# A 128x128 identity matmul added to each score step of the sliding-window layer, and two weight splits placed earlier among VectorE's SSD work

**Profile.** How to read it: one execution, slowest core, us unless ns; L and a number is a source line. 1 busy time by engine, 2 the same in 40 slices (tenths; PEclk the granted TensorE clock), 3 DMA queues, 4 the chain that set the end, 5 groups by cost and what they waited for, 6 DMA issues and landing times.

```text
span 2399.8 us, 30136 instructions
## 1 busy us (share of the span) xinstructions
PE 2196.4 (92%) x11655; PEld 1701.8 (71%) x11655; DVE 1559.8 (65%) x2593; ACT 890.2 (37%) x1898; POOL 475.7 (20%) x649
## 2 busy tenths in 40 slices
PE   2989989999998999999899989899989998989997
PEld 2767768777886667777677866576767786667676
DVE  6575776774386776657856477764855547776483
ACT  1434161524233662543325363423312436342321
POOL 1312131412014551202200012202420001130230
PEclk7999989999998999999999999999999999999998
DMA  7450546143473005330222212122222221122221
GB/s 241 131 158 18 132 124 165 19 140 89 100 178 83 2 1 139 94 110 1 70 88 71 77 36 71 53 71 70 71 70 88 70 77 36 59 64 71 71 70 53
DMA packets 224623, 200.12 MB, mean 83 GB/s; under 512 B 87939, under 2 KB 207587, under 8 KB 224227
## 3 DMA queue, kind: packets, MB, share of 16 engines
q1 hardware_dynamic: 212963, 156.26, 23.1%
q0 software_dynamic: 11520, 41.95, 5.8%
HBM read 195.04 MB, written 2.10 MB: 82 GB/s over the span
## 4 chain that ended last, share of the span: by engine, by line
PE 68%; DVE 15%; ACT 7%; POOL 4%; issue 3%; DMA 2%; SPq 0%; DVEq 0%; ACTq 0%; POOLq 0%
PE bank L547 17%; PE bank L548 16%; PE bank L549 16%; PE bank L686 5%; PE bank L700 2%; DMA mix<-in_ada_w 2%; DVE wring_parts L1665 2%; POOL h_parts L2535 2%; PE bank L852 1%; PE bank L984 1%; DVE bank L1793 1%; DVE whi_parts L1664 1%; POOL pt L2569 1%; ACT pr L1328 1%; DVE mix L1901 1%
## 5 line engine op out<-in xcount | busy, mean ns | idle before, releaser
L548 PE MATMUL bank<-h_parts,whi_parts 128*128 128x512 f32 x1216 | 485.8, 400 | 0.0
L1665 DVE TENSOR_TENSOR wring_parts<-wring,whi_parts 128x2048 fp32r<-128x2048 f32 (+1 forms) x124 | 285.4, 2301 | 4.3
L548 PEld LDWEIGHTS bank<-h_parts,whi_parts 128*128 128x128 f32 x1216 | 231.1, 190 | 54.6 <-issue 0.8
L1664 DVE CAST whi_parts<-wring 128x2048 fp32r<-128x2048 f32 (+1 forms) x124 | 153.5, 1238 | 145.0 <-PE bank L549 120.5
L548 PE MATMUL bank<-mix_parts,whi_parts 128*128 128x512 f32 x512 | 202.5, 396 | 0.0
L547 PE MATMUL bank<-vt_parts,whi_parts 128*128 128x512 f32 (+1 forms) x440 | 181.6, 413 | 4.9 <-DVE wring_parts L1665 4.9
L549 PE MATMUL bank<-vt_parts,wring_parts 128*128 128x512 f32 (+1 forms) x440 | 174.8, 397 | 0.0
L547 PE MATMUL bank<-pt_parts,whi_parts 128*128 128x512 f32 x368 | 151.9, 413 | 13.0 <-ACT kb L1231 5.3
L1793 DVE CUSTOM_DVE_ANT_0 bank<-bank,causal 128x256 f32<-128x256 f32 (+3 forms) x256 | 120.4, 512 | 65.9 <-PE bank L686 64.0
L2510 POOL DMA_DIRECT2D mix<-in_ada_w x80 | 63.9, 798 | 475.9 <-DVE mix L1901 469.4
L686 PE MATMUL bank<-kb,qb 64*128 64x128 f32 (+3 forms) x1024 | 143.4, 353 | 8.6 <-ACT pr L1274 5.7
(11 more groups left out here) (429 smaller groups left out, 4981.9 us busy)
## 6 DMA issues: line engine op xcount, KB each, us to landing
wring<-in_w_in SPq DMA_DIRECT2D x60, 1024.0 KB, 5.4
mix<-in_ada_w POOLq DMA_DIRECT2D x80, 512.0 KB, 4.8
wring<-in_w_out SPq DMA_DIRECT2D x16, 1024.0 KB, 5.2
wring<-in_mla_w_in SPq DMA_DIRECT2D x10, 1024.0 KB, 5.5
wring<-in_mla_w_out SPq DMA_DIRECT2D x8, 1024.0 KB, 5.0
wring<-in_swa_w_in SPq DMA_DIRECT2D x32, 256.0 KB, 4.6
wring<-in_nsa_w_in SPq DMA_DIRECT2D x32, 256.0 KB, 4.5
wring<-in_nsa_w_in SPq DMA_DIRECT2D x6, 1024.0 KB, 5.5
```

The source lines that it names most:

```text
L548: pe.matmul(bank, lh, rl, start=False, stop=False)
L1664: chain(dve.tensor_copy(high, whole))
L1665: dve.tensor_tensor(low, whole, high.bitcast(F32), ALU.subtract).then_inc(done, 1)
```

**Old kernel.**

- time, median of 3: 2404.04 us (2401.52 to 2406.33)
- profiled execution, its own time: 2401.52 us
- its span in the trace: 2399.8 us
- mean granted TensorE clock: 0.963
- TensorE busy: 2196.4 us (92%)
- VectorE busy: 1559.8 us (65%)
- ScalarE busy: 890.2 us (37%)
- GpSimd busy: 475.7 us (20%)
- chain that ended last: TensorE 68%, VectorE 15%, ScalarE 7%, GpSimd 4%

**Computes.**

```python
def banded_attention(q, k, v, window, block_q, sinks=None):   # 16 heads of 64, window 128, block_q 128
    ...
        s = jnp.einsum('bqkgd,bskd->bkgqs', qb, kb, preferred_element_type=jnp.float32) * scale
        ...
        s = jnp.where(mask, s, NEG_INF)
        if sinks is not None:
            sink = jnp.broadcast_to(sinks.astype(jnp.float32).reshape(KV, G)[None, :, :, None, None],
                                    s.shape[:-1] + (1,))
            p = jax.nn.softmax(jnp.concatenate([s, sink], axis=-1), axis=-1)[..., :-1]
        ...
        return jnp.einsum('bkgqs,bskd->bqkgd', p.astype(v.dtype), vb)

def ssd_mixer(xbc, dt_raw, conv_w, conv_b, dt_bias, a_log, d_skip):   # 8 heads
    ...
    a_cs = jnp.cumsum(jnp.moveaxis(dt * a, 2, -1), axis=-1)
    seg = a_cs[..., :, None] - a_cs[..., None, :]
    lmat = jnp.exp(jnp.where(causal, seg, -jnp.inf))
    cb = jnp.einsum('bclgn,bcsgn->bcgls', cm, bm)
    y_diag = jnp.einsum('bcgls,bcgrls,bcsgrp->bclgrp', cb, lmat, xdt)
    ...
```

**Patch.** In layer 1 each `score` step gets one more matmul, identity by identity in float32, into the first 128 columns of the second bank; the score matmul that follows starts those columns anew. In the SSD part of VectorE's program the two `prepare()` calls, which stood after head 4 and after the last `ssd_out`, stand after head 2 and after head 6 (there behind `ssd_out(1)`). The units and their order are the same.

```diff
@@ score(m), TensorE @@
                         for s in range(2):
                             row, e = slice(s * HD, s * HD + 1), sink_of(u, s)
                             pe.matmul(b[s][:, n:n + 1], ones[row, :], sink[row, e:e + 1], start=True, stop=True)
+                        pe.matmul(b[1][:, 0:P], ident[:, :], ident[:, :], start=True, stop=True)
@@ SSD heads, VectorE @@
                     segments("seg", e)
                     if e in (4, 6):
                         ssd_out(e // 2 - 2)
-                    if e == 4:
+                    if e in (2, 6):
                         prepare()
                 cnt(w_ready, 2 * NT)
                 ssd_out(2)
                 ssd_out(3)
-                prepare()
                 dve.wait_ge(*cnt(rstd_ready))
```

**After the run.** Run time went up by 0.86%.

| | before | after |
|---|---|---|
| time, median | 2405.15 us (2401.52 to 2406.33) | 2424.97 us (2424.18 to 2427.84) |
| ratio of the times, with its 95% interval | | 1.0086 (1.0068 to 1.0102) |
| profiled execution, its own time | 2401.52 us | 2426.81 us |
| its span | 2399.8 us | 2425.1 us |
| mean granted TensorE clock | 0.963 | 0.954 |

The change costs 19.8 us. The ratio is not the quotient of the two medians (that would be 1.0082). The two profiled executions lie 25.3 us apart, 5.5 us more than the medians.

The account below looks back on a forecast made before the run. It took TensorE to bound the sliding-window layer and the last GpSimd head to end SSD; plus 7.8 us for the matmuls and minus 1.5 us in SSD gave 6.3 us more, 2410.3 us, range 2405.0 to 2415.5.

Parts of the forecast that it names:

- That TensorE bounds the sliding-window layer, and the matmuls are paid for: Sliding-window layer: TensorE is busy 28.73 of 31 us, then 34.93 of 36 us, so 32 added matmuls cost time.
- That there was no lost clock to win back there: Sliding-window layer: granted clock already 1.00 in both profiled stretches, so keeping TensorE busier wins nothing.
- The price of 0.30 us a matmul: Sliding-window layer: each added float32 matmul counts as two transpose-like passes, estimated 0.30 us, 9.6 us in all.
- The 1.8 us taken off for idle time: Sliding-window layer, first stretch: TensorE's 2.3 us of idle time takes up 1.8 us of the added matmuls.
- The term as a whole: Sliding-window layer: the added matmuls, 9.6 us less 1.8 us for idle time, cost plus 7.8 us.
- SSD, minus 1.5 us: SSD heads: moving both splits ends head 7 2.2 us earlier in layer 4, about 0.7 us later in layer 5.
- The gap that was to go: SSD, layer 4: GpSimd idles 6.07 us for the split ahead of segments(5); heads 4 and 5 come some 5 us earlier.
- That the first split's delay is harmless: SSD, layer 4: the first split waits for the gate projection and delays head 3 by some 2 us, which is hidden.
- That taking the second split away from the end frees nothing: End of SSD: removing the split there gains nothing, as the norm's reciprocal root came later than it.

**Why the prediction was wrong.**

It forecast a slowdown of 6.3 us, 2410.3 us with a range up to 2415.5 us; the time is 2424.97 us, 19.8 us slower. The direction was right, the size was not, and one of its two terms had the wrong sign. By the traces the main cause of the slowdown is the TensorE time of the 32 identity matmuls: with them alone the kernel took 2414.96 us against 2402.43 us, 12.5 us more (ratio 1.0040, 1.0013 to 1.0068), and the attention of that layer grew by 10.4 us there and by 11.8 us with the whole change. The rest is for the most part the second weight split, moved in among SSD's last heads: with both splits moved and no matmul added the ratio was 1.0043 (1.0006 to 1.0080), and the heads took 3.7 us longer in each of two layers than in the profile before.

- **That TensorE bounds the sliding-window layer, and the matmuls are paid for: right.** TensorE's idle time went from 1.1 us to none in the second stretch, and the layer grew.
- **That there was no lost clock to win back there: right for the executions whose trace shows the full clock, but it was read from one execution only.** In others of kernels without the matmul the clock does fall there, see below; the median doesn't profit.
- **The price of 0.30 us a matmul: mis-sized.** It was scaled from the transposes, which take 0.16 us each (twice that would be 0.32). A float32 matmul of that size is two passes, and each one's weight load took 0.189 us, against 0.141 us for a transpose; the next work began 0.42 us later. With 32 columns in place of 128 it was still 0.34 us, so the columns make only a small part. In the steady part four steps went from 7.87 to 9.55 us, 0.42 us a step: 13.4 us for 32 matmuls in place of 9.6 us.
- **The 1.8 us taken off for idle time: too little.** Where VectorE also splits weights four steps went from 8.87 to 9.55 us, 0.17 us a step in place of 0.42: there 12 steps hid 3 us of it. By luck this error took back a third of the one in the price. The term as a whole was 7.8 us and came out at 10.4 us with the matmul alone, just 13.4 less 3, and at 11.8 us with the whole change, in a trace with more of the lower clock.
- **SSD, minus 1.5 us: this step failed, by 9 us, and in sign.** It came out at 3.7 us twice. Four parts of it were wrong. Heads 4 and 5 were to come 5 us earlier in layer 4, as the first split no longer stands in front of head 5. But the wait for TensorE's gate projection (matrix products that TensorE puts in between the heads, and that must be done before a weight slot is free) took 6.4 us with the split's 3.5 us behind it, and the gap on GpSimd just moved ahead by two heads, from 6.07 us in front of head 5 to 5.60 us in front of head 3; GpSimd finished head 5 29.5 us after the first row matmul, before the change 29.6 us. The gate projection itself ran in part at a lower clock, 0.43 us a matmul in place of 0.23 us, and took 9.1 us in place of 6.2. The gap that was to go was also not the split's alone: just ahead of the split one VectorE operation that mostly takes 0.69 us took 5.54 us. In every layer of every profile where that operation took 0.69 us and the split stood at its old place, there was no gap in front of head 5. And the second split was given the 3.5 us that it takes alone. It ran beside GpSimd's products of head 6, took 4.6 us and stretched four of them from 3.8 to 6.4 us. That GpSimd and VectorE slow each other was seen in the trace before, where four products took 5.40 us beside the split in layer 5; it was used to explain the past and not applied to the new place.
- **That the first split's delay is harmless: right for that split alone.** With it alone moved the heads took 1.2 and 1.7 us less than in the profile before, the kernel 2401.03 us against 2402.43 us (0.9949 to 1.0013, no measurable difference). With the second alone moved they took 3.2 and 1.8 us more. With both moved they took 2 us more than with the second alone, where the first gate projection took the same 7.8 us.
- **That taking the second split away from the end frees nothing: right by the traces.** TensorE began the next projection 3.1 to 3.8 us after the last value matmul in the profiles with the split at the end and 3.1 to 3.6 us after it in those without. With the split behind head 7 the heads ended 2.0 and 1.5 us later and the kernel took 2405.05 us against 2404.79 us; an interval of 0.3% either way is too wide to show those few microseconds.

The 3.7 us a layer are themselves a comparison of unlike layers. The heads of unchanged SSD code took 39.9 to 42.6 us, depending on how long TensorE took for the first gate projection at the clock it was granted. Where that time is the same, the whole change costs 4.7 to 5.5 us a layer and the second split alone 3.2 to 3.5 us. Most of the latter is sharing and not waiting: with the split placed one head later VectorE waited 0.28 us in place of 2.43 us, four products on GpSimd took 6.81 us, and the heads still took some 3 us longer. Each of these numbers rests on one or two profiles.

The Trainium skill, SBUF — State Buffer, section "Who interferes with whom", says that GpSimd shares a pair of SBUF ports with VectorE, that casts in a two-port mode and operations with two SBUF inputs take it, and that whoever comes second is blocked for the whole instruction. The traces agree that the two hold each other up: four products took 3.77 us for head 6 before the change and 6.38 us beside a cast and a subtraction, while two ScalarE activations at the start of that split took 0.60 and 0.59 us, the same as in the kernel where no split ran beside them. The products lost 2.6 us and the split 1.1 us, together about the 3.5 us that the split takes alone, as it would be if they took turns. The wait can also last longer than one instruction: the VectorE operation of 5.54 us stood behind seven products in a row (last section).

Some 6 us of the distance between the two profiled executions lie in unchanged code with a lower clock (for instance 142.6 us that became 144.7 us at a mean clock of 0.96 in place of 1.00). As the medians are only 19.8 us apart, most of that is taken for the difference of two executions. Why the clock fell there was not tested.

**What to carry to other kernels.**

Price an added float32 matmul by the start-to-start time of float32 matmuls of its own kind, weight loads included, and not by transposes: on a saturated TensorE every one is paid in full. Before a piece of work is moved forward on an engine, look at three things at its new place: what it will wait for there, whose chain then waits behind it, and which other engine it will run beside. A gap that one piece of work leaves on a chain is no gain if the same piece opens it again at its new place. And before a few microseconds of a stage are put down to a change, see how much the stage varies in kernels that leave it alone, and compare where the clock was the same.

**What the runs showed of the hardware.**

VectorE can be held by GpSimd for long, too. In the kernel before, one operation with two SBUF inputs, which mostly takes 0.69 us, took 5.54 us in layer 4 and ended just after GpSimd's run of products did (it ended at 1503.46). It stood behind seven of these products in a row, not behind one. The same operation took 5.54 to 5.58 us in three other profiles, once in each, and all four times TensorE's first gate projection had run at the full clock; at the lower clock it came 1.5 us or more later, and took 0.69 us.

```profile
1498.46 5.54 DVE L2339 SCALAR_TENSOR_TENSOR mix<-tmp,mix 128x512 f32<-128x512 f32 x1
```

```profile
1501.34 2.12 POOL L2569 TENSOR_TENSOR pt<-pr,kb 128x384 f32<-128x384 f32 x3
```

In the sliding-window layer the clock has a costly way to fall. In the profiled executions of the two kernels with both splits and with only the first split moved, neither of which has the identity matmul, TensorE was at the lower level, 1.2 GHz, for some 51 us of that layer. The stretches of the first of them, then four rows from inside the long one:

```profile
425.00:448.00 23.00, 21.64 (x224) 16.13 (x222) 19.33 (x69) 14.10 (x49) 11.51 (x20) 1.00 0.25 47
448.00:500.00 52.00, 52.00 (x330) 38.54 (x328) 27.26 (x102) 18.60 (x68) 16.63 (x32) 0.51 0.00 1
500.00:520.00 20.00, 18.93 (x151) 14.67 (x150) 12.89 (x35) 6.09 (x20) 4.92 (x9) 1.00 0.00 1
```

```profile
467.22 0.59 PE L679 MATMUL bank<-sink,ones 1*128 1x1 f32 x4
467.74 1.23 PE L686 MATMUL bank<-kb,qb 64*128 64x128 f32 x8
468.89 1.11 PE L700 MATMUL bank<-ident,raw 128*128 128x128 f32 x4
469.94 1.12 PE L888 MATMUL bank<-pt,vt 128*64 128x128 f32 x8
```

TensorE was never idle in it, and had waited 0.92 us for GpSimd just before the clock fell; but the kernel before has the same wait of 0.92 us at the same step, and its clock stayed at 1.00, so the wait alone doesn't bring the fall. The four transposes took 1.11 us in place of 0.66, and the attention took 20 us longer in one of the two profiles and 21 us in the other. The Trainium skill, TensorE: Matmul & The Clock Gate, section "Seeing it yourself", warns that recorded clock events have been seen unreliable and stuck low for over 50 us; here the matmuls themselves were slower, so the record was right.

Of 110 timed executions of kernels without the added matmul, the kernel before among them, 22 took 12 us or more above the median of their kernel. Of 24 of kernels with it, whether 32 or 128 columns, none did. So the matmul may keep the clock from falling there. It would then pay some 10 us in every execution for about 20 us in one of five, and the median loses. That these long executions are those with the low clock was seen in two profiles only (none of the other six profiles is of an execution that far above its median, and none has such a stretch); the link from the matmul to the clock is not shown.
